# Two transformer blocks in fp32 on one core: a reordered first block, output tiles computed inside four attention cores, and two wide matmuls in place of three narrow ones

## The diff under test

It has these parts, which run from the first instruction to the last layer.

- **A, feature phase.** The blocks come in the order gq gq gz gk gk gz small gv gv. x is loaded in two halves of its columns, with the first weight chunk between them, and only one chunk is split before the activations' first half. Feature transposes go into the middle of the following block (`within`). The convolution's taps (`conv_tap`) and the splits of single chunks alternate on VectorE. The sums of squares are made in four parts of 8 matmuls of 64 columns while the blocks run, GpSimd's power in four parts too. The gates' arithmetic is spread between splits, the last convolution goes into levels 2 and 3 of the delta rule, and the 16 transposes of v into levels 4 and 5.
- **B, delta rule.** Norm rows and decay matrices alternate in UP and AC; k.k comes before the transposes of k; q.k and the first masked operands come in pairs of groups, the latter in four buffers instead of two; the four multiplications of q.k by the triangle leave GpSimd's stream between levels 0 and 1 and stand one in each of levels 1 to 4.
- **C, fox q and k.** All chunks of their first block are split before the delta rule ends, those of the second on ScalarE between the squares of the output, and on VectorE before it waits for the output's norm (`ro_done`).
- **D, fox core.** TensorE's waits for the evacuation of fox v and of the gates move from before the core into it; the scores use four banks instead of two; division by the sums is as in F.
- **E, FFN with convolution.** The last hidden transpose moves into the down product before it, and one split of the last chunks before the product.
- **F, attention core.** `out_tile` computes in iteration i from 4 on the K-tile i-4 of the first output block (6 matmuls of 512 columns, to UP); the core has 12 iterations, and the second output block's chunks are split in its last ones. VectorE's subtraction for pair i-4 stands right behind the maxima of pair i, and `normalise_pair` divides with 2 tensor_tensor instructions (a broadcast of the sums) instead of 4 tensor_scalar.
- **G, squared-ReLU FFN.** hT holds high and low side by side, and in iterations 2 to 7 of each layer `use_wide` makes one matmul of 512 columns (w high by [high | low]) and one of 256 (w low by high) in place of three of 256. The result takes UP and TP; ScalarE copies the correction half, VectorE adds it (2 instructions), and one scalar_tensor_tensor makes relu and square.

The core of the diff:

```diff
-        blk_gqkv = [b for j in range(3) for b in two_blocks(w_in_v, gq0 + j * D)]
+        blk_gq = two_blocks(w_in_v, gq0)
+        blk_gz = [w_in_block(gz0)]
+        blk_gk = two_blocks(w_in_v, gq0 + D)
+        blk_gz.append(w_in_block(gz0 + COLS))
...
-            upto(pe, "sq_qk", 2)
-            for n in range(32):
-                which, h, t = n // 16, (n % 16) // 2, n % 2
-                sq = slot(6 + which).rearrange("p (h s) -> p h s", s=S)
-                last = M(tpb(0, 1, n), tk_(sq, h, t), ones[:, 0:1], start=True, stop=True)
+                for n in range(8 * m, 8 * m + 8):
+                    h, t = (n % 16) // 2, n % 2
+                    last = M(acc(3, 64, 64 * (n % 8)), sq[:, h, t * P:(t + 1) * P], ones[:, 0:64], start=True, stop=True)
...
+            block_mm(blk_gq[0])
+            block_mm(blk_gq[1], within=lambda: feature_transpose(0))
+            block_mm(blk_gz[0], within=lambda: feature_transpose(1))
+            block_mm(blk_gk[0], within=lambda: norm_sums(0))
+            block_mm(blk_gk[1], within=lambda: feature_transpose(2))
+            norm_sums(1)
+            block_mm(blk_gz[1], within=lambda: feature_transpose(3))
+            block_mm(blk_small)
+            norm_sums(2)
+            block_mm(blk_gv[0])
+            norm_sums(3)
+            block_mm(blk_gv[1], within=lambda: feature_transpose(4), late=lambda: gate_sums_pe(pe, M))
...
-                if level == 0:
-                    for g in range(4):
-                        upto(pool, "at_done", g + 1)
-                        v = unit(DT)[:, 4 * g:4 * g + 4, :]
-                        pool.tensor_tensor(v, v, tri[:, :].unsqueeze(1).broadcast_to([P, 4, P]), ALU.mult)\
+                if 1 <= level < 5:
+                    g = level - 1
+                    upto(pool, "at_done", g + 1)
...
+            def normalise_pair(h):
+                link(V.reciprocal(esum_v[:, :, h:h + 2], esum_v[:, :, h:h + 2]))
+                for t in range(NT):
+                    both = lg_t[:, h % 6:h % 6 + 2, LT[t]]
+                    last = V.tensor_tensor(both, both, esum_v[:, t, h:h + 2].unsqueeze(2).broadcast_to([P, 2, (t + 1) * P]),
+                                           ALU.mult)
...
-                    if i >= 3:
-                        dve.wait_ge(oh_done, pb + i - 2)
-                        V.tensor_tensor(hTl[:, i - 3, :], acc((i - 3) % 2, S), hTh[:, i - 3, :].bitcast(F32),
-                                        ALU.subtract).then_inc(ol_done, 1)
+                    if 4 <= i < PAIRS:
+                        output_low(i - 4)
...
+            def out_tile(it, p, pb):
+                _, c0, cs_, g = items[it]
+                c = c0 + p // 2
+                pe.wait_ge(ol_done, pb + p + 1)
+                part = slice(p % 2 * COLS, (p % 2 + 1) * COLS)
+                w_hi, w_lo = wh[:, c % SPL, part], wl[:, c % SPL, part]
+                for t in range(NT):
+                    a_hi = hTh[:, p, t * P:(t + 1) * P]
+                    M(bank(g, t), a_hi, w_hi, start=p == 0, stop=False)
+                    M(bank(g, t), a_hi, w_lo, start=False, stop=False)
+                    ins = M(bank(g, t), hTl[:, p, t * P:(t + 1) * P], w_hi, start=False, stop=p == PAIRS - 1)
...
+            def use_wide(c, it, k0):
+                for k in range(2):
+                    both = hT[:, k0 + k, :, :].rearrange("p c s -> p (c s)")
+                    for m in range(4):
+                        cols = slice(m * P, (m + 1) * P)
+                        out_ = (up if m < 2 else tpb)(m % 2)
+                        M(out_, w_hi[:, k, cols], both, start=k0 + k == 0, stop=False)
+                        ins = M(out_[:, 0:S], w_lo[:, k, cols], hTh[:, k0 + k, :], start=False,
+                                stop=k0 + k == KD - 1)
...
+            def sum_relu_squared(j):
+                dve.wait_ge(relu_done, j + (b - it_n[0] + 1))
+                for bank_pair, cols in ((UP, slice(0, COLS)), (TP, slice(COLS, 2 * COLS))):
+                    v = hid[:, cols].rearrange("p (m s) -> p m s", s=S)
+                    last = V.tensor_tensor(v, bank_pair[:, :].rearrange("p (m s) -> p m s", s=COLS)[:, :, 0:S],
+                                           v, ALU.add)
+                last.then_inc(sum_done, 1)
+                dve.wait_ge(sum_done, j + (b - it_n[0] - 2 * f + 1))
+                V.scalar_tensor_tensor(hid[:, :], hid[:, :], 0.0, hid[:, :], ALU.max, ALU.mult)\
```

683 lines of the change are left out of this document (437 added, 246 removed).

## What the kernel has to compute

```python
# first block, one layer
hn = rmsnorm(h, norm_mix)
fq, fk, fv, ff, gq, gk, gv, ga, gb, gz, gate_fox, gate_gdn = split_in(hn @ w_in)
log_f = log_sigmoid(ff + fox_f_bias)
y_fox = fox_attention(fq, fk, fv, log_f)          # 8 heads of 128, softmax(q.k + sums of log_f)
qkv = silu(causal_dwconv([gq, gk, gv], conv_w))   # 4 taps
q, k = l2norm(cq), l2norm(ck)
g, beta = -exp(a_log) * softplus(ga + dt_bias), sigmoid(gb)
o = gated_delta_rule(q, k, v, g, beta)            # chunks, a triangular solve for each
y_gdn = rmsnorm(o) * silu(gz)
h = h + (sigmoid(gate_fox) * (y_fox @ w_branch_fox)
         + sigmoid(gate_gdn) * (y_gdn @ w_branch_gdn)) @ w_out
up = causal_dwconv(rmsnorm(h) @ w_up, ffn_conv_w)  # 2 x 2816 columns, 3 taps
h = h + (silu(u_gate) * u_val) @ w_down
x = rmsnorm(h)
# second model, four layers; the mixer is dsa, swa, mla, dsa: 16 heads each, softmax attention
for i in range(4):
    x = x + mixer_i(rms_norm(x), ...)              # ends with @ w_out (1024 x 1024)
    x = x + square(relu(rms_norm(x) @ w_up)) @ w_down   # 4096 hidden columns
```

## The kernel as it stood

| | |
|---|---|
| median of 3 runs | 1968.5 us (1967.12 to 1975.12) |
| profiled execution, its own time | 1974.12 us |
| its span | 1972.4 us |
| TensorE's mean granted clock | 0.932 |
| bytes read | 268 MB |

### Its profile

One profiled execution on the slowest core, in us unless ns is written; L12 is line 12 of the kernel. 1 busy time (PEld: TensorE's weight loads), 2 busy tenths in 40 slices (PEclk: granted clock), 3 DMA queues, 4 the chain that ended last, 5 costly groups with the idle time before them and its releaser, 6 DMA issues.

```text
span 1972.4 us, 27959 instructions
## 1 busy us (share of the span) xinstructions
PE 1771.8 (90%) x10124; PEld 1531.3 (78%) x10124; DVE 1142.7 (58%) x1926; ACT 919.3 (47%) x1470; POOL 195.4 (10%) x281
## 2 busy tenths in 40 slices
PE   6988889999999978699998799994699999769999
PEld 5777887787788866499986599983479998649997
DVE  4754435446677765765556665554455556576554
ACT  4352143454554443554445554455554445255443
POOL 3002531010000001300001400001000000130000
PEclk9987999999999986799998999997799999689999
DMA  7440006535555452056664156553046566105562
GB/s 233 128 132 7 1 1 183 173 114 183 170 177 184 157 171 94 1 175 188 190 184 158 33 182 186 186 161 108 1 150 190 183 191 177 64 18 182 185 189 87
DMA packets 157903, 270.27 MB, mean 137 GB/s; under 512 B 15148, under 2 KB 41211, under 8 KB 157819
## 3 DMA queue, kind: packets, MB, share of 16 engines
q1 hardware_dynamic: 156299, 263.35, 43.0%
q0 software_dynamic: 1504, 5.79, 0.9%
q10 hardware_dynamic: 16, 0.00, 0.0%
HBM read 268.04 MB, written 1.07 MB: 136 GB/s over the span
## 4 chain that ended last, share of the span: by engine, by line
PE 79%; DVE 10%; ACT 6%; POOL 2%; issue 2%; DMA 0%; SPq 0%; DVEq 0%; ACTq 0%; POOLq 0%
PE p_AC L2050 11%; PE p_AC L2052 11%; PE p_AC L2051 10%; PE p_UP L2050 6%; PE p_UP L2052 6%; PE p_UP L2051 6%; PE p_UP L2070 5%; PE p_UP L2069 5%; PE p_UP L2068 5%; PE p_TP L2100 3%; ACT t_lg L1291 2%; DVE t_wl L1666 2%; PE p_UP L982 1%; PE p_AC L994 1%; POOL t_sm L1625 1%
## 5 line engine op out<-in xcount | busy, mean ns | idle before, releaser
L1666 DVE TENSOR_TENSOR t_wl<-t_raw,t_wh 128x1024 fp32r<-128x1024 f32 (+2 forms) x524 | 608.1, 1170 | 556.6 <-ACT t_wh L1193 554.4
L1193 ACT ACTIVATE t_wh<-t_raw 128x1024 fp32r<-128x1024 f32 (+2 forms) x524 | 527.0, 1015 | 599.5 <-PE p_AC L2052 254.2
L2050 PE MATMUL p_AC<-t_wh,t_uTh 128*128 128x512 f32 x612 | 242.3, 396 | 20.9 <-DVE t_wl L1666 17.9
L2070 PE MATMUL p_UP<-t_hTh,t_wl 128*128 128x256 f32 x896 | 253.6, 283 | 0.0
L2069 PE MATMUL p_UP<-t_hTl,t_wh 128*128 128x256 f32 x896 | 253.6, 283 | 0.0
L2068 PE MATMUL p_UP<-t_hTh,t_wh 128*128 128x256 f32 x896 | 253.4, 283 | 0.0
L2050 PE MATMUL p_UP<-t_wh,t_hTh 128*128 128x512 f32 (+3 forms) x576 | 229.0, 398 | 25.1 <-DVE t_wl L1666 15.7
L2051 PE MATMUL p_AC<-t_wl,t_uTh 128*128 128x512 f32 x612 | 241.1, 394 | 0.0
L2052 PE MATMUL p_AC<-t_wh,t_uTl 128*128 128x512 f32 x612 | 241.0, 394 | 0.0
L2052 PE MATMUL p_UP<-t_wh,t_hTl 128*128 128x512 f32 (+3 forms) x576 | 225.4, 391 | 0.0
L2051 PE MATMUL p_UP<-t_wl,t_hTh 128*128 128x512 f32 (+3 forms) x576 | 225.3, 391 | 0.0
(11 more groups left out here) (314 smaller groups left out, 2462.7 us busy)
## 6 DMA issues: line engine op xcount, KB each, us to landing
t_raw<-in_w_up SPq DMA_DIRECT2D x128, 512.0 KB, 3.7
t_raw<-in_w_down SPq DMA_DIRECT2D x128, 512.0 KB, 3.8
t_raw<-in_w_in SPq DMA_DIRECT2D x72, 512.0 KB, 3.8
t_raw<-in_w_up SPq DMA_DIRECT2D x88, 256.0 KB, 4.2
t_raw<-in_a_w_in SPq DMA_DIRECT2D x26, 512.0 KB, 3.7
t_raw<-in_w_down SPq DMA_DIRECT2D x44, 256.0 KB, 3.2
t_raw<-in_a_w_out SPq DMA_DIRECT2D x16, 512.0 KB, 3.4
t_raw<-in_b_w_in SPq DMA_DIRECT2D x12, 512.0 KB, 3.6
```

The lines of the kernel that those rows point to most:

```text
L1193: A_(wh[:, c % SPL, 0:size(c)], raw[:, c % RAW, 0:size(c)], ACT.Copy).then_inc(high_done, 1)
L1666: V.tensor_tensor(wl[:, c % SPL, 0:n], raw[:, c % RAW, 0:n], wh[:, c % SPL, 0:n].bitcast(F32), ALU.subtract).then_inc(split_done, 1)
L2050: M(outs[t], a_hi, w_hi[:, k, :], start=first and k == 0, stop=False)
L2070: ins = M(out_, w_lo[:, k, cols], a_hi, start=False, stop=k0 + k == KD - 1 and m % 2 == 1)
```

## Forecast, written ahead of the run

TensorE, busy 90% of the span, was taken as the bound, to gain by waiting less or doing less. Terms summing to 100.2 us gave 1873.9 from the profiled 1974.1, 1868.3 from the median; forecast 1870, range 1845 to 1906.

## On the chip

Run time went down by 4.3%.

The changed kernel takes 1885.14 us (median of 4 runs, 1880.51 to 1885.45), the kernel before 1968.01 (median of 4). The ratio is 0.9566, with a 95% interval of 0.9539 to 0.9593: 4.3% faster. I had forecast 1870 with a range of 1845 to 1906. The profiled execution of the changed kernel has its own time of 1885.4, at the median; that of the kernel before, 1974.1, lay 6.1 above its median. So the traces differ by 88.8 us of span and the medians by 83.

A forecast was written before the change was run, and what follows sets the result against it.

The forecast's parts named there:

- the start: Feature phase: first matmul earlier through one split instead of four and half of x first, 5.9 us taken of 6.3.
- clock, sums and transposes: Feature phase: 10 us from less time at 1.2 GHz, 4.8 from sums of squares, 3.8 from v's transposes moved away.
- 0.92 of 118 us is 19 us at 1.2 GHz: Delta rule: granted clock 0.92 over 118 us means 19 us slow, worth up to 9 us; 5.4 taken.
- the tail: Attention cores: from the last pair's maxima through the first output block, 18.1 us falling to about 12.5.
- (a): Rival, reordered streams: new hand-overs between engines eat half the gain, 1903 to 1918 us; chance 0.14.
- (b): Rival, attention cores: a pair's division stays contended with GpSimd at 2.3 us, 10 us less gain, 1880; chance 0.12.
- (c): Rival, squared-ReLU FFN: a 512-column matmul costs two narrow ones, 0.24 not 0.227, so no gain there, 1880; chance 0.07.
- (d): Rival, squared-ReLU FFN: the hidden tile's chain outgrows its 10.9 us cover and the kernel gets slower, above 1975; chance 0.02.
- (e): Rival, whole kernel: waits only move because the named releasers aren't the real ones, 1960 to 1978 us; chance 0.03.

The follow-up runs named there:

- start: The changed kernel with all four chunks of the first block split before the activations' first half, x still in halves: 1890.03 us, ratio 0.9591.
- taps_grouped: The changed kernel with the four taps of each of the first four convolutions in one piece on VectorE, behind a block's four splits: 1892.28 us, ratio 0.9609.
- fox_waits: The changed kernel with TensorE's waits for the evacuations of fox v and of the gates back before the fox core: 1892.09 us, ratio 0.9608.
- pool_first: The changed kernel with GpSimd's four multiplications of q.k by the triangle back between levels 0 and 1 of the delta rule: 1892.75 us, ratio 0.9611.
- ffn0_tail: The changed kernel with the first FFN's last hidden transpose behind the whole down product and the last chunks' splits behind the gated product: 1887.31 us, ratio 0.9580.
- tile_after: The changed kernel without output tiles in the four attention cores; the first output block and all splits stand behind the core: 1890.70 us, ratio 0.9603.
- low_last: tile_after with VectorE's subtraction for pair i-3 at the end of iteration i again, as before the change: 1905.23 us, ratio 0.9675.
- scalar_norm: The changed kernel with the four attention cores' division as before, four tensor_scalar for a pair instead of two tensor_tensor: 1885.27 us, ratio 0.9564.

## Looking back

### Why the prediction was right, and where it was not

**A** came out as summed, 36.7 for 37.5: the start 5.2 for 5.9 (but by the splits' order, where I gave 2.8 to the half of x), TensorE's idle time 16.5 less (19.4 to 2.9) for my 13, and its busy time 15.5 less (129.6 to 114.1) for my 18.6 of clock, sums and transposes together. The granted clock is 0.96 where I had asked for 0.93. start shows 5 of the 37 us and taps_grouped 8; the block order, the sums in four parts and the transposes that moved are read from the trace and were not undone one by one.

**C and D** came to 15.5 for 14.5. fox_waits shows 7.1 of them for D's 8. No run undoes C: the wait of 4.59 before the second fox q block is gone, and 8.4 us are left for my 6.5.

**B** failed in the size of one term: "0.92 of 118 us is 19 us at 1.2 GHz, worth up to 9; I take 5.4". From k.k to level 1 the trace has 9.87 (144.70 to 154.57) for my 10.9 and 19.66 before, so that term gained 9.8 for my 8.8, and pool_first shows that its mechanism was right. Ahead of k.k 1.3 us were gained (18.98 and 17.68). From level 1 to the first fox q block it has 82.73 and had 79.80 (282.14 - 202.34 in the earlier trace rows): 2.9 more, of which the added transposes, 2.7 by my count, are the main part. Windows of these three pieces, of the kernel before and then of the changed one, show where the slow clock lay (PEclk is the third figure from the end):

```profile
164.00:182.70 18.70, 17.92 (x137) 17.73 (x137) 7.58 (x18) 4.54 (x9) 0.00 (x0) 0.85 0.01 2
182.70:202.30 19.60, 10.39 (x82) 9.35 (x80) 13.43 (x28) 1.97 (x8) 12.05 (x10) 0.77 0.00 0
202.30:282.10 79.80, 76.86 (x656) 76.10 (x656) 31.98 (x54) 21.16 (x40) 33.42 (x24) 0.97 0.01 1
```

```profile
127.02:144.70 17.68, 15.13 (x129) 14.48 (x127) 14.19 (x33) 10.26 (x16) 0.00 (x0) 1.00 0.28 87
144.70:154.57 9.87, 9.87 (x88) 9.87 (x89) 7.12 (x20) 2.18 (x8) 6.24 (x5) 1.00 0.01 2
154.57:237.30 82.73, 77.93 (x682) 76.67 (x681) 44.48 (x79) 26.60 (x59) 39.02 (x28) 1.00 0.01 1
```

Of the 19 us at 1.2 GHz 9 lay between k.k and level 1 (0.77 of 19.6), where they belong to the 9.8 that is counted already; I counted them twice. 5.6 lay ahead of k.k, worth 2.8, of which 1.3 arrived, since TensorE now idles 2.6 us there (17.68 - 15.13) and not 0.8. And 4.8 lay in the levels, worth 2.4, which went into waits too: 4.8 us idle now for 2.9.

**E** was 4 and is 2.6 against before and 3.9 against ffn0_tail. As the stage differs by 3.7 us between traces of the same code, these don't exclude the 4.

**F** is right as a sum, 22.4 for 22.5, and wrong in its working. I had "a pair takes 4.04 us ... set by VectorE's maxima, the exponentials, two copies and the subtraction in a ring", but I gave the whole gain to the tail and let the period be 4.1. The tail did shrink as said, from 18.3 to 13.2 us in layer 1 (I had said 12.5), and up to the last maxima the four cores took as long as before, 130.2 for 130.7. But that this stretch came out unchanged is luck: tile_after and low_last show that the moved subtraction alone takes 14 us, most of it by shortening the ring, and that the tiles gain only 7 to 8 more, because they lengthen it again, to periods of 4.2 to 4.7. I had the subtraction's place as a bound only ("shortens a period by 0.3", where tile_after shows 0.3 to 1.0), and for the tiles I named the scores that queue behind them but gave that no price. The two errors cancel. The old division, which I put at 1.0 us for a pair alone from rows of 128 columns, is 1.26, as two of its four instructions have 256. It lies outside the ring, so this changed nothing.

**G** is the term furthest off: 4.6 for 10.2. I took 0.227 for a 512-column matmul from the down product, where it follows its like. Beside one of 256 it is more: 0.3525 for the pair where I had 0.347, so 0.0075 is saved for each of 768 pairs and not 0.0133, and 0.04 an iteration is lost in the down product behind (10.95 for 10.91). The rule of the Trainium skill, "TensorE: Matmul & The Clock Gate", section "Back-to-back issue gap", N/2.4 + 2.5 ns for the gap of an isolated matmul, would save 0.0025; the trace lies between it and me.

**The comparison.** The sum of the parts was 100.2, the traces gave 88.8 and the medians 83. Between the first two G lacks 5.6 us and B 3.3. The remaining 6 us are none of the steps': the profiled execution of before was a long one. I had seen that and taken the same difference off both, which holds for a shift that all executions have, not for one execution's waits. Of the rivals, (a) didn't come (its parts add up to 1908 to 1918, where I had 1903 for the lower end). (b) is excluded by scalar_norm, as the division isn't in the ring. (c) is half true, since G gave less than half of what I took. (d) and (e) didn't come: in the FFN TensorE is busy all of the time, and the waits named in the rows went.

### What to carry to other kernels

When an instruction is put into a loop of several engines, look for what is queued behind it on its engine: the output tile filled idle time, but the next scores stood behind it, and one place later, behind these scores, it cost the pairs 5 us in place of 12. Move first what is cheap and waits long (a 0.42 us subtraction ahead of VectorE's next maxima was worth 14 us), and only then fill gaps. And price an instruction by its interval beside the neighbours that it will have, not by its interval among its like.
